# GELU at the eviction from PSUM instead of after y's way through DRAM, with taps, slab loads and GLU products reordered

### Which function is being tuned?

```python
def s5_mixer(x, lam_re, ..., c_re, c_im, d_skip, w_glu, h0_re, h0_im):
    ...                                   # 64 groups of 16 channels, 64 complex states each
    h_re = acr * h0r - aci * h0i + bcr    # states by an associative scan over time
    h_im = acr * h0i + aci * h0r + bci
    y = (jnp.einsum('gcp,blgp->blgc', c_re.astype(f32), h_re)
         - jnp.einsum('gcp,blgp->blgc', c_im.astype(f32), h_im)
         + d_skip.astype(f32).reshape(S5_GROUPS, S5_GROUP) * u)
    y = jax.nn.gelu(y.reshape(B, L, D_MODEL)).astype(x.dtype)
    ag = jnp.einsum('bld,de->ble', y, w_glu)
    a, g = jnp.split(ag, 2, axis=-1)
    out = a * jax.nn.sigmoid(g)
    return out, h_re[:, -1], h_im[:, -1]

def trunk(x, ...):                        # layer 0: mLSTM, layer 1: S5
    for layer in range(2):
        h = rms_norm(x, p['norm_mix_g'][layer])
        out, ... = mlstm_mixer(h, ...) if layer == 0 else s5_mixer(h, ...)
        x = x + out
        x = x + sq_relu_mlp(rms_norm(x, p['norm_ffn_g'][layer]), w_up[layer], w_down[layer])
    y = rms_norm(x, p['norm_final_g'])
```

### What does the change do?

- ScalarE's eviction of each tile's answers applies GELU instead of a copy; the GELU after the fetch is gone, and the high part is made straight from the fetched tile (`y_hi`), its low part by `y_lo`.
- Each fetched tile has a buffer of its own: two are `acc` and `sqb`, six are slots of `U2` whose answers are stored already (before, they went into `late`, and GELU's result into two buffers in turn).
- The second pair of taps is loaded ahead of the last store and the third load of inputs.
- VectorE's low parts of GLU slabs 81 and 82 stand behind all states, each ahead of four tiles' low parts (before, inside the state loop).
- The loads of slabs 83 and 84 stand behind y's last store and last fetch (before, ahead of the store of tile 6).
- TensorE takes slab 81's and 82's products in turns of tiles 0 to 3, 4 to 6 and 4, then the rest (before, seven tiles of slab 81 first).

```diff
--- before.py
+++ after.py
@@ -246,7 +246,7 @@
         GT = (GT0[:], unat[:, 2:4].rearrange("p a n -> p (a n)")[:, 0:8 * P].rearrange("p (g m) -> p g m", g=8))
         hN = unat[:, 4, 0:2 * B * GP].rearrange("p (r b g) -> p r b g", r=2, b=B)
 
-        yv = (acc[:], sqb[:])
+        yv = [acc[:], sqb[:]] + [U2[:, 8 * k:8 * k + 8, :].rearrange("p g b -> p (g b)") for k in range(6)]
         taps_pair = [late[:, j // 2, 4 * (j % 2):4 * (j % 2) + 4].rearrange("p a n -> p (a n)")[:, 0:16 * P]
                      .rearrange("p (g m) -> p g m", g=16) for j in range(4)]
         taps_of = [taps_pair[k // 2][:, k % 2 * 8:k % 2 * 8 + 8] for k in range(KT)]
@@ -339,8 +339,8 @@
         (u_ready, y7_out, row_sel, r2_pe, r2_act, r2_ready, un_ready) = sems(
             "u_ready y7_out row_sel r2_pe r2_act r2_ready un_ready")
 
-        (s5_set, gs_ready, gt_done, gt_ready, v_done, h_ready, cols_ready, hst_ready, sy_done, yev_ready, gel_done) = sems(
-            "s5_set gs_ready gt_done gt_ready v_done h_ready cols_ready hst_ready sy_done yev_ready gel_done")
+        (s5_set, gs_ready, gt_done, gt_ready, v_done, h_ready, cols_ready, hst_ready, sy_done, yev_ready) = sems(
+            "s5_set gs_ready gt_done gt_ready v_done h_ready cols_ready hst_ready sy_done yev_ready")
 
         (ssend_pe, ssend_rows, sig_done, glu_done) = sems(
             "ssend_pe ssend_rows sig_done glu_done")
@@ -481,8 +481,7 @@
         GB = (6, 6, 2, 2, 2, 2, 2, 2)
         A2 = ps[:, 0].rearrange("p (r q c) -> p r q c", r=2, q=4)
         R2P = ps[:, 1, 0:COLS]
-        GELUS = {6: (0, 1), 7: (2, 3, 4, 5), 9: (6,), 10: (7,)}
-        GELU_LOS = {7: (0, 1), 8: (2, 3), 9: (4, 5), 10: (6, 7)}
+        Y_TILES = {6: (0, 1), 7: (2, 3), 8: (4, 5, 6, 7)}
         Y_GROUPS = ((0, 1), (2, 3), (4, 5), (6,), (7,))
         YB = (0, 2, 6, 0, 2)
         FILL = {0: 16, 6: 10, 7: 10}
@@ -680,11 +679,11 @@
 
             sp.wait_ge(slab_done, product_no(I_GLU) - 1)
             load_taps(0)
+            load_taps(1)
+            load_u(2)
             store_u(KT - 1)
-            load_u(2)
-            load_taps(1)
+            load_taps(2)
             load_u(3)
-            load_taps(2)
 
             def store_y(n, steps):
                 first, last = Y_GROUPS[n][0], Y_GROUPS[n][-1]
@@ -700,16 +699,19 @@
                 else:
                     sp.wait_ge(y2_out[n % 2], 16 * T * (n // 2 + 1))
                 for k in Y_GROUPS[n]:
-                    sp.dma_start(late[:, 0, k], d_y[k * P:(k + 1) * P].rearrange("p t b -> p (t b)")).then_inc(yn_in[k], 16)
+                    sp.dma_start(yv[k], d_y[k * P:(k + 1) * P].rearrange("p t b -> p (t b)")).then_inc(yn_in[k], 16)
+
+            def load_glu(i):
+                load_slab(sp, I_GLU + 2 + i, 0, slab_glu[:, :, P + D * (1 - i):2 * P + D * (1 - i)])
 
             for n in range(len(Y_GROUPS)):
-                if n == 3:
-                    for i in range(2):
-                        load_slab(sp, I_GLU + 2 + i, 0, slab_glu[:, :, P + D * (1 - i):2 * P + D * (1 - i)])
                 store_y(n, range(4) if n == 4 else range(T))
                 if n == 0:
                     load_taps(3)
+                if n == 4:
+                    load_glu(0)
                 fetch_y(n)
+            load_glu(1)
             sp.wait_ge(ssend_rows, 1)
             for hf in range(2):
                 for ri, a in enumerate((s_re, s_im)):
@@ -1229,12 +1231,9 @@
                 block_act(b)
             plain_act()
 
-            def gelu(k):
+            def y_hi(k):
                 act.wait_ge(yn_in[k], 16 * T + 16)
-                act.wait_ge(hid_ready, HID0[1] - KT + max(k - 1, 0))
-                nc.scalar.activation(blocks(yv[k % 2]), steps(late[:, 0, k]), ACT.Gelu_apprx_tanh).then_inc(gel_done, 1)
-                act.wait_ge(gel_done, k + 1)
-                nc.scalar.activation(hid_hi[:, k], yv[k % 2], ACT.Copy).then_inc(hhi_done, 1)
+                nc.scalar.activation(blocks(hid_hi[:, k]), steps(yv[k]), ACT.Copy).then_inc(hhi_done, 1)
 
             act.wait_ge(r2_pe, 1)
             nc.scalar.activation(R2[:], ps[:, 6, 0:COLS], ACT.Sqrt, bias=eps[:, 0:1], scale=1.0 / D).then_inc(r2_act, 1)
@@ -1256,17 +1255,17 @@
             columns(1)
             split_hi(act, I_GLU, 0)
             split_hi(act, I_GLU + 1, 0)
-            for i in range(KT + 3):
+            for i in range(KT + 1):
                 if 0 < i < KT - 1:
                     gains_out(i + 1)
-                if 0 <= i - 1 < KT:
+                if i:
                     k = i - 1
                     act.wait_ge(sy_done, k + 1)
                     if k + 2 < KT:
                         columns(k + 2)
                     nc.scalar.activation(U2[:, 8 * k:8 * k + 8, :].rearrange("p (q a) b -> p a q b", a=2),
                                          ps[:, 6:8, 0:4 * COLS].rearrange("p a (q b) -> p a q b", q=4),
-                                         ACT.Copy).then_inc(yev_ready, 1)
+                                         ACT.Gelu_apprx_tanh).then_inc(yev_ready, 1)
                     if k == KT - 1:
                         act.wait_ge(yev_ready, KT)
                         for n in range(4, T):
@@ -1277,8 +1276,8 @@
                     for k in range(KT - 2, KT):
                         last = nc.scalar.activation(hP[:, :, 4 * k:4 * k + 4], Hst[:, k % 2, :, :, COLS], ACT.Copy)
                     last.then_inc(cols_ready, 1)
-                for k in GELUS.get(i, ()):
-                    gelu(k)
+                for k in Y_TILES.get(i, ()):
+                    y_hi(k)
             act.wait_ge(ssend_pe, 1)
             nc.scalar.activation(srow[:].rearrange("p a b -> p (a b)"), ps[:, 4, :], ACT.Copy)
             nc.scalar.activation(prow[:], ps[0:2 * GP, 5, 0:P], ACT.Copy).then_inc(ssend_rows, 1)
@@ -1803,21 +1802,20 @@
                 V.tensor_tensor(Hst[:, s, 0, :, B + 1:], rot[:, 1], A2[:, 0], ALU.subtract)
                 V.tensor_tensor(Hst[:, s, 1, :, B + 1:], rot[:, 0], A2[:, 1], ALU.add).then_inc(hst_ready, 1)
 
-            def gelu_lo(k):
+            def y_lo(k):
                 dve.wait_ge(hhi_done, HID0[1] - KT + 1 + k)
                 dve.wait_ge(sy_done, 6 if k < 4 else 8)
-                V.tensor_tensor(hid_lo[:, k], yv[k % 2], hid_hi[:, k].bitcast(F32), ALU.subtract).then_inc(hid_ready, 1)
+                V.tensor_tensor(blocks(hid_lo[:, k]), steps(yv[k]), blocks(hid_hi[:, k].bitcast(F32)), ALU.subtract).then_inc(hid_ready, 1)
 
             dve.wait_ge(s5_set, 1)
-            for i in range(KT + 3):
-                if i < KT:
-                    states(i)
+            for i in range(KT):
+                states(i)
                 if i + 2 < KT:
                     normalised(i + 2)
-                if i in (4, 5):
-                    split_lo(dve, I_GLU + i - 4, 0)
-                for k in GELU_LOS.get(i, ()):
-                    gelu_lo(k)
+            for i in range(2):
+                split_lo(dve, I_GLU + i, 0)
+                for k in range(4 * i, 4 * i + 4):
+                    y_lo(k)
 
             with dve.Fori(0, 4) as j:
                 for q in range(2):
@@ -2250,15 +2248,17 @@
                     own_taps(i - 1)
                     state_taps(i - 1)
             y_of = (hid_ready, HID0[1] - KT)
-            product(pe, I_GLU, 0, hid, y_of, range(KT - 1))
+            product(pe, I_GLU, 0, hid, y_of, range(4))
+            product(pe, I_GLU + 1, 0, hid, y_of, range(4))
+            product(pe, I_GLU, 0, hid, y_of, range(4, KT - 1))
+            product(pe, I_GLU + 1, 0, hid, y_of, range(4, 5))
             pe.wait_ge(pool_pre, 1)
             pe.wait_ge(cols_ready, KT + 1)
             for i in range(4):
                 nc.tensor.transpose(ps[:, 4, i * P:(i + 1) * P], hN[:, i // 2].rearrange("p b g -> p (b g)")[:, i % 2 * P:(i % 2 + 1) * P], ident[:])
             nc.tensor.transpose(ps[0:2 * GP, 5, 0:P], hP[:].rearrange("p r g -> p (r g)"), ident[:]).then_inc(ssend_pe, 1)
-            product(pe, I_GLU + 1, 0, hid, y_of, range(4))
             product(pe, I_GLU, 0, hid, y_of, (KT - 1,))
-            product(pe, I_GLU + 1, 0, hid, y_of, range(4, KT))
+            product(pe, I_GLU + 1, 0, hid, y_of, range(5, KT))
             with pe.Fori(0, 7) as j:
                 for q in range(2):
                     product(pe, I_GLU + 2 + q, j, hid)
```

### What did one profiled run look like?

The page is one execution under the profiler, slowest core; times in us unless marked ns, Lnnn a source line. Parts: engine busy times, 40 slices in busy tenths (PEclk is TensorE's granted clock), DMA queues, the critical chain, the costliest instruction groups (busy, mean ns, idle before and its releaser), DMA issues.

```text
span 1321.8 us, 24666 instructions
## 1 busy us (share of the span) xinstructions
PE 1277.9 (97%) x10085; PEld 1241.0 (94%) x10085; DVE 849.9 (64%) x1246; ACT 512.1 (39%) x775; POOL 344.0 (26%) x353
## 2 busy tenths in 40 slices
PE   6999999999999999999999987999999999999997
PEld 5999998789999999999999987999999999999997
DVE  5663336857788488573685695434786686785785
ACT  5311136523453453331342135222552543542553
POOL 0000005525200000799999661122000000000011
PEclk9999999989999999999999987999999999999999
DMA  6223232312322323152223995233223223223212
GB/s 170 64 74 84 82 96 73 84 45 82 110 89 74 108 80 93 51 113 86 77 83 108 181 164 132 83 91 112 64 90 103 64 96 96 71 89 112 79 64 73
DMA packets 214412, 121.99 MB, mean 92 GB/s; under 512 B 34816, under 2 KB 210616, under 8 KB 214336
## 3 DMA queue, kind: packets, MB, share of 16 engines
q1 hardware_dynamic: 213504, 120.74, 33.7%
q10 hardware_dynamic: 832, 0.21, 0.1%
HBM read 110.18 MB, written 10.75 MB: 91 GB/s over the span
## 4 chain that ended last, share of the span: by engine, by line
PE 82%; DVE 7%; SPq 3%; DMA 3%; ACT 2%; issue 2%; POOL 1%; ACTq 0%; DVEq 0%; POOLq 0%
PE ps L405 57%; PE ps L2118 19%; SPq L658 2%; DVE wlo L389 1%; PE ps L1861 1%; DMA late<-d_taps 1%; DMA Cst<-in_state_mlstm_C 1%; DVE x L1662 1%; DMA xtok<-in_x_prompt 1%; DMA out<-Cst 1%; PE ps L1990 1%; SPq L678 1%; PE ps L1871 0%; ACT qkvo L1047 0%; PE ps L2001 0%
## 5 line engine op out<-in xcount | busy, mean ns | idle before, releaser
L405 PE MATMUL ps<-xg_hi,whi 128*128 128x288 f32 x1424 | 305.2, 295 | 1.1 <-DVE wlo L389 0.5
L405 PE MATMUL ps<-xg_hi,wlo 128*128 128x288 f32 x1424 | 304.6, 295 | 0.0
L405 PE MATMUL ps<-xg_lo,whi 128*128 128x288 f32 x1424 | 303.2, 294 | 0.0
L405 PEld LDWEIGHTS ps<-xg_hi,whi 128*128 128x128 f32 x1424 | 228.1, 188 | 2.7 <-issue 1.1
L405 PEld LDWEIGHTS ps<-xg_lo,whi 128*128 128x128 f32 x1424 | 228.0, 188 | 0.0
L405 PEld LDWEIGHTS ps<-xg_hi,wlo 128*128 128x128 f32 x1424 | 227.7, 188 | 0.0
L384 ACT ACTIVATE whi<-raw 128x1024 fp32r<-128x1024 f32 x83 | 87.7, 1058 | 274.9 <-PE ps L405 267.4
L389 DVE TENSOR_TENSOR wlo<-raw,whi 128x1024 fp32r<-128x1024 f32 x83 | 130.9, 1577 | 63.2 <-ACT whi L384 62.9
L405 PE MATMUL ps<-hid_hi,whi 128*128 128x288 f32 x640 | 139.2, 299 | 5.9 <-DVE hid_lo L1809 5.6
L405 PE MATMUL ps<-hid_hi,wlo 128*128 128x288 f32 x640 | 137.2, 296 | 0.0
L405 PE MATMUL ps<-hid_lo,whi 128*128 128x288 f32 x640 | 137.1, 295 | 0.0
(11 more groups left out here) (402 smaller groups left out, 2216.8 us busy)
## 6 DMA issues: line engine op xcount, KB each, us to landing
raw<-in_ffn_w_up SPq DMA_DIRECT2D x64, 512.0 KB, 4.0
raw<-in_ffn_w_down SPq DMA_DIRECT2D x24, 1024.0 KB, 5.0
raw<-in_mlstm_w_in SPq DMA_DIRECT2D x25, 512.0 KB, 3.8
raw<-in_ffn_w_down SPq DMA_DIRECT2D x16, 512.0 KB, 3.8
raw<-in_s_w_glu SPq DMA_DIRECT2D x16, 512.0 KB, 3.8
raw<-in_mlstm_w_out SPq DMA_DIRECT2D x8, 512.0 KB, 3.7
late<-d_taps SPq DMA_DIRECT2D x32, 128.0 KB, 6.9
d_u<-unat SPq DMA_DIRECT2D x64, 36.0 KB
```

What stands on the lines that cost most here:

```text
L405: last = nc.tensor.matmul(ps[:, 2 * s + c, 0:HN], w[:, s, k, :], a[:, k, c * HN:(c + 1) * HN], start=(k == 0 and n == 0), stop=(k == KT - ...
```

### How long did it take before?

| what | value |
|---|---|
| median of 3 runs | 1316.44 us (1315.42 to 1320.03) |
| profiled execution, its own time / span | 1323.55 us / 1321.8 us |
| busy TensorE (matmul) / VectorE / ScalarE / GpSimd | 97% / 64% / 39% / 26% of the span |
| granted TensorE clock, mean | 0.986 |
| share of `late<-d_taps` transfers in the chain that ended last | 1% |
| TensorE busy, 790 to 800 us, 10.00 us | 8.24 us |
| TensorE busy, 810 to 815 us / 815 to 820 us, 5.00 us each | 3.24 us / 2.02 us |
| granted clock, 810 to 815 / 815 to 820 / 820 to 825 / 825 to 830 us | 0.88 / 0.50 / 0.59 / 1.00 |

### What was predicted before the run?

Between state-space layer and gated product, y's chain through VectorE, eviction, store, fetch, GELU and split was the limit, not TensorE. Products ending 11 us sooner, less 1 to 2 us of side costs, gave 1306.5 us, range 1302 to 1312.

### Did it help?

The edit hardly moved the run time (-0.3%).

The changed kernel takes 1313.7 us (median of 20 runs, 1310.84 to 1318.31) against 1317.41 us for the kernel before (20 runs, 1314.57 to 1321.17): a ratio of 0.997, 95% interval 0.9961 to 0.9979. That is 3.7 us or 0.3% less. The forecast was 1306.5 us, 9.9 us less than the 1316.44 us (median of the first three runs) from which it was worked out.

A forecast was written before the change was run, and what follows sets the result against it.

The forecast's parts named there:

- The last state result comes about 4 us sooner: State loop: loading the second taps earlier ends VectorE's 1.67 us wait; splits of 1.91 and 1.22 us move behind the states.
- The slower eviction with GELU holds back the last taps by 0.6 us: End of the state taps on TensorE: the last eviction, now GELU, could hold them back by about 0.6 us.
- The last eviction, freed from the queue of GELUs, starts some 10 us sooner: ScalarE: the last eviction, at 812.43 behind GELUs of tiles 2 to 5, can start at 806.0, or 802 with earlier states.
- From the end of that eviction to the fetched tile it takes the same 6.3 us as before: The last tile's store and fetch: an unchanged 6.3 us from eviction's end brings the tile near 810 to 812.
- The last tile needs 0.7 us of copy and 0.8 us of subtraction; strided subtractions and the later slab load cost 1 to 2 us: High and low parts after the last fetch: 0.7 us copy, 0.8 subtraction; 1 to 2 us taken off for side costs.
- TensorE's two products end 11 us sooner: TensorE's 96 matmuls over two slabs: started near 802, they end near 818, where the next slab had begun at 829.33.
- the forecast's 818 us: Time in the profile near which TensorE's matmuls over two slabs should end.
- the forecast's 810 to 812 us: Time in the profile near which the last fetched tile should arrive.
- The gain of the stage comes off the median: After the two slabs: what follows is bound by TensorE and keeps its length, so the gain shortens the whole kernel.

### Why was the prediction wrong?

The direction was right and the size was not: about 10 us were forecast (11 from the profile, less 1 to 2 for side costs), 3.7 us were measured. The stage meant below runs from VectorE's reciprocal of the norms, which opens the S5 layer's hand-over to its gated product, to the first matmul of slab 83, the third of the product's weight slabs; it took 83.3 us in the profiled execution before and 77.2 us after. Point by point:

- **The last state result comes about 4 us sooner.** Right in size. Counted from the reciprocal that opens the stage, it is ready at 54.1 us for 57.9. 3.1 us of weight splits left the loop; with the splits alone put back, the last state result was ready at 56.8 us. The early load of taps took away TensorE's wait for the second pair (2.35 us). VectorE's 1.67 us wait before the states of tile 4 was gone too, but a wait of 0.81 us before those of tile 3 had come. How much of this is the taps' new order is not shown: with the old order VectorE's waits for TensorE behind the first states summed to 0, 1.67, 1.80 and 5.2 us in four profiled executions of different kernels, with the new one to 0, 0.55, 0.81 and 1.22 us. So the 4 us owe something to chance.
- **The slower eviction with GELU holds back the last taps by 0.6 us.** Wrong, and of no weight. GELU from PSUM takes 0.63 us, as the copy did, and TensorE's wait for the last eviction but one was 0.75 us before and after. What GELU did cost came early: ScalarE's load of the function's table, 1.28 us, now stands ahead of the first eviction, and TensorE waited 0.62 us for that eviction. The 1.26 us of the old GELU came from reading the fetched tile with a step of 72 elements: the plain copy that now reads it so takes 1.26 us too, where the contiguous one took 0.69 us.
- **The last eviction, freed from the queue of GELUs, starts some 10 us sooner.** Right: 56.2 us behind the reciprocal for 66.4, in these two profiled executions.
- **From the end of that eviction to the fetched tile it takes the same 6.3 us as before.** This is the step that failed. It took 14.2 us (796.73 to 810.94). The 6.3 us had been measured where the eviction was so late that SyncE's queue was free again when it came: the queue's last fetch was issued by 811.77, the eviction ended at 813.06 and its stores were issued from 813.09. Now the eviction is early and the four of its eight stores that SyncE issues wait from 796.73 to 803.57, behind the fetches of tiles 4 and 5, the stores of tile 6, the 1.8 us for which the last of them lands, and its fetch. The queue was a second limit, hidden behind the first and nearly as long.
- **The last tile needs 0.7 us of copy and 0.8 us of subtraction; strided subtractions and the later slab load cost 1 to 2 us.** Copy and subtraction of the last tile took 1.23 and 1.19 us, 0.9 us more than the sum had, and for the weight slab loaded later TensorE waited 0.2 us. The subtractions take 1.19 us or more for 0.76, but they stand beside TensorE's work. With the queue's order changed, TensorE was busy for 15.18 of the 15.37 us of these products, with the same subtractions.
- **TensorE's two products end 11 us sooner.** The stage ended 6.1 us sooner in the pair of profiled executions and the medians say 3.7 us. With the stores issued one group ahead of the fetches, the one cause taken away, the stage took 71.6 us, where the forecast's 818 us mean 72.0 us (818 less 746.02, the time of the reciprocal before), and the kernel 1307.9 us (ratio 0.9929, 0.9915 to 0.9942). The last tile then reached ScalarE at 64.2 us, where the forecast's 810 to 812 us mean 64 to 66, although eviction to arrival took 7.9 us and not 6.3. So the queue's order is what the forecast missed.
- **The gain of the stage comes off the median.** Only in part: the sum took the stage of one long execution (1323.55 us, with a mean granted clock of 0.88 in the stage) off a median of 1316.44 us. The stage of the changed kernel is 6.1 us shorter than that one and its median only 3.7; with the stores one group ahead it is 11.7 us, and the median 9.1 (1307.9 against 1316.95 us for the kernel before, run beside it). The stage of a typical execution before was not profiled, so how much of this is the base stays open.

The main cause of the measured outcome: SyncE's queue handles y's groups strictly in turn, and keeps most of what the earlier eviction won. With the next group's stores issued ahead of the wait for the last group's, the kernel took 1307.9 us (0.9929 of the kernel before), where the changed kernel took 1313.7 (0.997). y's way through memory had two limits, which TensorE waits for. One was ScalarE's program order (GELUs ahead of the last eviction), the other SyncE's queue (slab loads, stores, landing, fetch, strictly in turn). GELU at the eviction alone lifts the first and gave nothing: 1316.64 us, ratio 1.0 (0.9986 to 1.0014), although the last eviction came 6.1 us sooner. Moving the two slab loads behind y's stores alone lifts a part of the second and gave nothing: 1319.09 us, 1.0007 (0.9986 to 1.0027). Both together gave 1312.63 us, 0.9949 (0.9928 to 0.997), all of the change's gain (0.997, 0.9961 to 0.9979); and the whole change with only the slab loads put back fell to 0.9998 (0.9989 to 1.0008). What the forecast expected beyond that stayed in the queue, which still handled a group's stores, their landing and their fetch before it looked at the next group.

The order of store, wait and fetch itself is needed: the Trainium skill, in "DMA: Bandwidth & Descriptors", section "Two DMAs through the same engine are not ordered", has the issuing engine wait on the first DMA's semaphore before it issues the one that reads what it wrote. What is not needed is that the next group's stores stand behind this wait; the same page's "Rules for kernel authors" says to issue a DMA early and to wait on its semaphore late. The runs agree: the same transfers, issued one group ahead, brought the last tile to ScalarE 6.9 us sooner (64.2 for 71.1 us behind the reciprocal) and the kernel from 1313.7 to 1307.9 us in the medians. The page's section "Issuing engines are not separate DMA queues" calls the time to initiate a DMA usually small beside the transfer. For one store the trace agrees, 0.44 us to issue and 1.8 us to land; but the eight stores of tile 6 in a row took 3.83 us to issue, twice the landing of the last.

Left open: what the new place of the weight splits is worth by itself (with them put back into the state loop the kernel took 1315.36 us, ratio 0.9983, 0.9971 to 0.9995, which overlaps the whole change's interval); what the new order of the taps is worth, which was not run alone; and what the new order of products is worth by itself, which was not run.

### What carries over to other kernels?

A time measured between two events ("eviction to arrival, 6.3 us") holds only as long as the engine or queue between them is free when the first event comes; before moving an event earlier, read the queue's own timeline and ask when it could have taken the work. Where a queue does store, wait, fetch for one group after another, issue the next group's stores ahead of the wait, and keep large loads that nobody needs yet behind the small transfers on the path. If two parts of a change each give nothing, time them together before dropping them: with two limits in a row each alone can only turn one wait into the other.

### What did the runs show of the hardware?

- GELU from PSUM cost the same as a copy: both take 0.63 us for 128 x 576. The Trainium skill, "ScalarE: Activation LUTs", section "Step-by-step: what each stage is for", says that throughput does not depend on the function, and the trace agrees. The step of the operand did matter: 1.26 us for 0.69 in ScalarE's copy, 1.19 us for 0.76 in VectorE's subtraction, when each element of the SBUF source lies 72 elements from the last. "Advanced Engine Details and Errata" of the Trainium skill, section "SBUF Cachelines", states a penalty when each access goes to another 16-byte line; the rows agree in direction.
- A wait of TensorE was paid twice where the clock fell behind it. Waits of 7.62 and 3.20 us were followed by rows at half clock (0.85 us for the first pair of matmuls and 0.69 for the next ones, where 0.53 and 0.43 are usual), and in the second case the four products behind it took 5.8 us for 3.6. Behind a wait of 2.31 us in the changed kernel the rows stayed at full clock. But the same kernel's first products ran at half clock from 798.48 to about 801.5 us, behind waits of only 0.98 and 0.44 us with 1 us of matmuls between them, so the length of the last wait alone does not tell:

```profile
798.48 0.82 PE L405 MATMUL ps<-hid_hi,whi 128*128 128x288 f32 x2 [0.44 <-DVE hid_lo L1808]
```

- Issuing was slower while large transfers ran: the eight stores of tile 6 took 3.83 us to issue behind small transfers, and right behind 1 MB of slab loads 5.33 us in the changed kernel with these loads put back and 7.60 us in the kernel before.
